# x turned between two slabs, its scaling cut in halves, and the decays copied by two engines, at the beginning of a mixer

**Profile.** The page is one execution under the profiler, slowest core; times in us unless marked ns, Lnnn a source line. Parts: engine busy times, 40 slices in busy tenths (PEclk is TensorE's granted clock), DMA queues, the critical chain, the costliest instruction groups (busy, mean ns, idle before and its releaser), DMA issues.

```text
span 2844.3 us, 42630 instructions
## 1 busy us (share of the span) xinstructions
PE 2685.4 (94%) x15459; PEld 2262.1 (80%) x15459; DVE 1921.4 (68%) x2167; ACT 1543.6 (54%) x1580; POOL 180.8 (6%) x209
## 2 busy tenths in 40 slices
PE   5999998999999999989999999999999999999997
PEld 3666887777777777768897987799897979877996
DVE  3444667999999999975686465645456874656554
ACT  3333546878888787854555443444335564534342
POOL 0000010000000000000082000000000820000000
PEclk9999998999999999999999999999999999999999
DMA  7344538999999999954343015444543430154444
GB/s 272 131 166 183 194 118 337 392 385 385 388 379 389 385 390 380 392 224 173 124 162 136 1 67 205 180 178 159 190 154 143 149 142 7 68 192 186 158 174 185
DMA packets 80079, 613.23 MB, mean 216 GB/s; under 512 B 16053, under 2 KB 21749, under 8 KB 24889
## 3 DMA queue, kind: packets, MB, share of 16 engines
q1 hardware_dynamic: 79928, 611.18, 56.2%
HBM read 610.10 MB, written 1.05 MB: 215 GB/s over the span
## 4 chain that ended last, share of the span: by engine, by line
issue 46%; PE 34%; DVE 8%; POOL 5%; ACT 4%; DMA 2%; POOLq 0%; DVEq 0%; ACTq 0%; SPq 0%
PE psum_scalar L1771 5%; PE psum_scalar L1772 5%; DVE weight_slabs_rounded L1730 3%; PE psum_vector L548 3%; PE psum_vector L550 2%; PE psum_vector L549 2%; POOL arena L3393 2%; PE psum_scalar L575 2%; ACT arena_rounded L1719 2%; PE psum_scalar L548 2%; PE psum_vector L1744 2%; PE psum_scalar L549 2%; PE psum_scalar L550 2%; POOL arena L3396 2%; DMA weight_slabs<-in_mixer_slabs 1%
## 5 line engine op out<-in xcount | busy, mean ns | idle before, releaser
L2143 DVE TENSOR_TENSOR weight_slabs_rounded<-weight_slabs,arena_rounded 128x2048 fp32r<-128x2048 f32 x208 | 477.8, 2307 | 366.8 <-ACT arena_rounded L2140 306.9
L2140 ACT ACTIVATE arena_rounded<-weight_slabs 128x2048 fp32r<-128x2048 f32 x208 | 396.1, 1913 | 395.4 <-PE psum_vector L550 236.7
L548 PE MATMUL psum_scalar<-arena_rounded,arena_rounded 128*128 128x256 f32 (+1 forms) x1456 | 474.7, 326 | 29.0 <-DVE weight_slabs_rounded L2143 15.2
L548 PE MATMUL psum_vector<-arena_rounded,arena_rounded 128*128 128x512 f32 (+3 forms) x1264 | 458.8, 363 | 20.2 <-DVE weight_slabs_rounded L2143 20.1
L1730 DVE TENSOR_TENSOR weight_slabs_rounded<-weight_slabs,arena_rounded 128x2048 fp32r<-128x2048 f32 x195 | 437.8, 2287 | 19.1 <-ACT arena_rounded L1719 11.2
L1719 ACT ACTIVATE arena_rounded<-weight_slabs 128x2048 fp32r<-128x2048 f32 x195 | 367.9, 1910 | 52.7 <-PE psum_scalar L1772 23.1
L550 PE MATMUL psum_vector<-arena_rounded,arena_rounded 128*128 128x512 f32 (+1 forms) x896 | 349.9, 391 | 0.0
L549 PE MATMUL psum_vector<-weight_slabs_rounded,arena_rounded 128*128 128x512 f32 x880 | 345.5, 393 | 0.0
L548 PEld LDWEIGHTS psum_scalar<-arena_rounded,arena_rounded 128*128 128x128 f32 x1456 | 280.7, 193 | 62.2 <-issue 24.7
L1771 PE MATMUL psum_scalar<-arena_rounded,arena_rounded 128*128 128x512 f32 x768 | 310.3, 404 | 19.8 <-DVE weight_slabs_rounded L1730 12.0
L548 PEld LDWEIGHTS psum_vector<-arena_rounded,arena_rounded 128*128 128x128 f32 (+2 forms) x1264 | 238.7, 189 | 62.4 <-DVE weight_slabs_rounded L2143 26.5
(11 more groups left out here) (487 smaller groups left out, 4414.8 us busy)
## 6 DMA issues: line engine op xcount, KB each, us to landing
weight_slabs<-in_layer_slabs SPq DMA_DIRECT2D x103, 2048.0 KB, 7.8
weight_slabs<-in_expert_slabs SPq DMA_DIRECT2D x195, 1024.0 KB, 8.0
arena<-in_expert_slabs SPq DMA_DIRECT2D x96, 1024.0 KB, 7.8
weight_slabs<-in_mixer_slabs SPq DMA_DIRECT2D x32, 2048.0 KB, 7.8
weight_slabs<-in_layer_slabs SPq DMA_DIRECT2D x6, 1024.0 KB, 5.5
arena<-in_mem SPq DMA_DIRECT2D x3, 1024.0 KB, 11.8
arena<-in_b_gate SPq DMA_DIRECT2D x6, 512.0 KB, 8.4
constants<-in_constants SPq DMA_DIRECT2D x1, 1043.5 KB, 9.5
```

Of the source, the lines that this page charges most:

```text
L548: pe.matmul(out, left[0], right[0], start=start, stop=False)
L2140: e.activation(fr(high), low, ACT.Copy).then_inc(S("weights_high"), 1)
L2143: e.tensor_tensor(fr(low), low, fr(high).bitcast(F32), ALU.subtract).then_inc(S("weights_split"), 1)
```

**Timings so far.**

- three executions: 2846.0, 2844.61, 2837.52 us
- median: 2844.61 us
- the profiled execution: 2846.07 us, span 2844.3 us
- TensorE (PE) matmul busy: 2685.4 us (94%)
- VectorE (DVE) busy: 1921.4 us (68%)
- ScalarE (ACT) busy: 1543.6 us (54%)

**Reference program.**

```python
mod_x = (silu(c) @ w_mod + b_mod)[:, None, :]        # 1024 -> 6 * 1024; the same for c_ctx
h_x = rms_norm(x, g_norm1) * (1.0 + sc1) + sh1       # 256 x 1024
h_c = rms_norm(ctx, g_norm1) * (1.0 + csc1) + csh1   # 256 x 1024
parts_x, parts_c = split_cols(h_x @ w_in), split_cols(h_c @ w_in)
...
la = [log_sigmoid(lr @ w_gate2[d] + b_gate2[d]) / 16 for d, lr in enumerate((lr_f, lr_b))]
...                                                  # attention scan, gating, merge, experts, second block
```

**Modification.** TensorE now turns x and the context after the first modulation slab, and takes the second slab and the row of vectors after that. The high part and the remainder of slab 4's first half are made ahead of x's scaling (on VectorE, between the two halves of that scaling). x's scaling and remainders are made in two halves of four chunks, each with a signal of its own, and the first projection waits for one half at a time. The forward decays stay in ring V and the backward ones go to ring A, copied by ScalarE; VectorE splits the next half slab after its copies rather than ahead of them.

```diff
@@ -157,12 +157,12 @@
     return t
 
 
-MIX_V, MIX_A = 138, 77
+MIX_V, MIX_A = 134, 81
 MOE_V, MOE_A, MOE_STEP = 6, 8, 8
 LAY_V, LAY_A = 132, 162
 LAY_DVE, LAY_ACT = 370, 96
 MEMORY_BANKS = 4
-MEMORY_AT = 63
+MEMORY_AT = 67
 LAY_USED = 36
 
 
@@ -637,18 +637,18 @@
 
             pe.wait_ge(S("silu_c"), 1)
             pe.wait_ge(S("strip_set"), 1)
-            for m_ in range(2):
-                mod_product(m_)
+            mod_product(0)
             pe.wait_ge(S("constants_in"), 16)
-            pe.wait_ge(S("vectors_in"), 96)
-            b = V.open()
-            V.close(pe.transpose(b[:, 0:96], vrow[0:96, :], ident[0:96, 0:96]))
             pe.wait_ge(S("xn_ready"), 1)
             for k in range(KC):
                 bank = A.open()
                 for j in range(2 * NT):
                     mm = pe.transpose(bank[:, j * P:(j + 1) * P], xn[:, j, k * P:(k + 1) * P], ident)
                 A.close(mm)
+            mod_product(1)
+            pe.wait_ge(S("vectors_in"), 96)
+            b = V.open()
+            V.close(pe.transpose(b[:, 0:96], vrow[0:96, :], ident[0:96, 0:96]))
             for m_ in range(2):
                 mod_apply(m_)
             for m_ in range(2, 4):
@@ -662,7 +662,7 @@
                                   part_of(w, slice(None), k), start=i + k == 0, stop=i == 1 and k == 3)
                 return mm
 
-            def project(ring, inputs, between=None):
+            def project(ring, inputs, between=None, halves=None):
 
 
                 nonlocal n_slab
@@ -682,6 +682,8 @@
                 else:
                     banks, w = [ring.open() for _ in range(NT)], []
                     for i in range(2):
+                        if halves is not None:
+                            pe.wait_ge(halves, i + 1)
                         w.append(half())
                         for t in range(NT):
                             mm = half_product(banks[t], inputs[0], w[i], i, t)
@@ -698,8 +700,7 @@
                 used_by(ring)
                 used(ring)
 
-            pe.wait_ge(S("h_ready"), 1)
-            project(A, (hx, hc), lambda: pe.wait_ge(S("h_ready"), 2))
+            project(A, (hx, hc), lambda: pe.wait_ge(S("h_ready"), 3), S("h_ready"))
             bank = V.open()
             for i, h in enumerate((hx, hc)):
                 for k in range(KC):
@@ -710,11 +711,10 @@
             pe.wait_ge(S("lr_ready"), 1)
             pe.wait_ge(S("small_weights_in"), SMALL_WEIGHTS)
             for t in range(NT):
-                banks = [V.open() for _ in range(4)]
                 for i in range(2):
-                    for d in range(2):
+                    for d, ring in enumerate((V, A)):
                         rows = decay_rows(i, d, 17)
-                        V.close(pe.matmul(banks[2 * i + d], lrT[rows, t * P:(t + 1) * P], w2[rows, :], start=True, stop=True))
+                        ring.close(pe.matmul(ring.open(), lrT[rows, t * P:(t + 1) * P], w2[rows, :], start=True, stop=True))
             mod_apply(4)
             project(A, (hx, hc))
             mod_product(5)
@@ -977,18 +977,20 @@
                 A.give(e.activation(turned_rows[:, k, :], A.take(), ACT.Copy))
             A.given()
             e.sem_inc(S("rows_turned"), 1)
+            weights.upto(mix_first(4))
             e.wait_ge(S("gain1_ready"), 1)
 
-            def modulated(row, whole):
-                for k in range(KC):
+            def modulated(row, whole, chunks):
+                for k in chunks:
                     step.go(e.activation(whole[:, k, :], turned_rows[:, k, row * T:(row + 1) * T], ACT.Identity,
                                          bias=modT[:, k, row:row + 1], scale=gain[:, row, k:k + 1]))
                 step.sync()
                 e.sem_inc(S("h_whole"), 1)
 
-            modulated(0, hx_whole)
+            modulated(0, hx_whole, range(0, 4))
+            modulated(0, hx_whole, range(4, KC))
             weights.upto(mix_first(4) + 1)
-            modulated(1, hc_whole)
+            modulated(1, hc_whole, range(KC))
             e.wait_ge(S("small_weights_in"), SMALL_WEIGHTS)
             step(e.activation(fr(wlr_high), wlr, ACT.Copy))
             e.sem_inc(S("h_whole"), 1)
@@ -1010,6 +1012,10 @@
                 copies(dsts[3:])
 
             both_inputs(4, [kx[:, t, :] for t in range(NT)] + [kc[:, t, :] for t in range(NT)])
+            for t in range(NT):
+                copies([la[:, t, BANK:2 * BANK] for la in (lax, lac)])
+            A.given()
+            e.sem_inc(S("la_by_scalar"), 1)
             for i, la in ((1, lac), (0, lax)):
 
                 e.wait_ge(S("abs_ready"), 2 - i)
@@ -1265,19 +1271,29 @@
             e.sem_inc(S("gain1_ready"), 1)
             e.wait_ge(S("rows_turned"), 1)
 
-            def modulated(row, pair, whole):
-                for k in range(KC):
-                    step.go(ts(pair[0][:, k, :], turned_rows[:, k, row * T:(row + 1) * T], gain[:, row, k:k + 1],
+            def modulated(row, high, chunks):
+                for k in chunks:
+                    step.go(ts(high[:, k, :], turned_rows[:, k, row * T:(row + 1) * T], gain[:, row, k:k + 1],
                                modT[:, k, row:row + 1], ALU.mult, ALU.add))
                 step.sync()
-                e.wait_ge(S("h_whole"), row + 1)
-                step(tt(pair[1], whole, pair[0].bitcast(F32), ALU.subtract))
-
-            modulated(0, hx, hx_whole)
+
+            def rests(nth, pair, whole, chunks):
+                e.wait_ge(S("h_whole"), nth)
+                cells = slice(chunks.start, chunks.stop)
+                step(tt(pair[1][:, cells], whole[:, cells], pair[0][:, cells].bitcast(F32), ALU.subtract))
+
+            first, second = range(0, 4), range(4, KC)
+            modulated(0, hx[0], first)
+            weights.upto(mix_first(4))
+            rests(1, hx, hx_whole, first)
+            e.sem_inc(S("h_ready"), 1)
+            modulated(0, hx[0], second)
+            rests(2, hx, hx_whole, second)
             e.sem_inc(S("h_ready"), 1)
             weights.upto(mix_first(4) + 1)
-            modulated(1, hc, hc_whole)
-            e.wait_ge(S("h_whole"), 3)
+            modulated(1, hc[0], range(KC))
+            rests(3, hc, hc_whole, range(KC))
+            e.wait_ge(S("h_whole"), 4)
             step(tt(fr(wlr), wlr, fr(wlr_high).bitcast(F32), ALU.subtract))
             e.sem_inc(S("h_ready"), 1)
             weights.until(4, 0)
@@ -1292,12 +1308,12 @@
             step.sync()
             e.sem_inc(S("lr_ready"), 1)
             mod_copy(4)
-            weights.until(4)
             for t in range(NT):
                 for la in (lax, lac):
-                    for d in range(2):
-                        V.give(e.tensor_copy(la[:, t, d * BANK:(d + 1) * BANK], V.take()))
+                    V.give(e.tensor_copy(la[:, t, 0:BANK], V.take()))
             V.given()
+            weights.until(4)
+            e.wait_ge(S("la_by_scalar"), 1)
             for i, la in ((1, lac), (0, lax)):
                 step(stt(tmp, la, -1.0, la, ALU.mult, ALU.max))
                 e.sem_inc(S("abs_ready"), 1)
```

**After the run.** New time over old: 0.9985, so close to no change.

The changed kernel takes 2838.34 us (median of 20 executions, 2836.25 to 2841.68), the kernel before 2843.43 us in the same comparison (20 executions, 2837.52 to 2850.58). The ratio is 0.9985, with a 95% interval of 0.9979 to 0.9991: faster by 0.15%, which is about 4.3 us by the ratio and 5.1 us by the medians. The profiled execution of the changed kernel took 2838.92 us.

The account below looks back on a forecast made before the run. TensorE's waits, first for x's rounded parts, later for the decays' copies, were taken to bound the kernel where the change acts. Terms 1 + 1.4, less up to 2, were summed as one to three microseconds gained: 2842 us, between 2833 and 2849.

Parts of the forecast that it names:

- its own terms, 1 and 1.4, less up to 2: First projection gains 1 us, decays 1.4, less up to 2 at the second projection's banks; stated as one to three.
- the 2 us allowed: Second projection: TensorE, waiting for a bank, may lose 2 us of clock again.
- an early start of x does not carry over: First projection: context waits for small weights released by a DMA at 57.64 us, starting near 59 against 61.85.
- the size of that term, 1 us: First projection: TensorE idles some 4 us before the context, loses 2 us at half clock; about 1 us remains of six.
- turning x between the slabs: First projection: turning x fills the wait for slab 1 and brings the gain vector some 2 us forward.
- turning x first would release slab 1's buffer: Slower case: slab 1 released a microsecond later, small transfers with it, both new waits drop the clock; 2849 us.
- the decays' chain, 1.4 us: Decays: copies fall from 16 to 8, a 2.28 us split moves in; absolute value 1 to 1.5 us earlier.
- TensorE then waits for a bank and loses clock: Second projection: TensorE arrives 5 us earlier, waits that long for ScalarE's chain, and may lose 2 us of clock.

Follow-up runs that it names:

- the first part alone: The changed kernel with the decays again made into ring V and copied by VectorE as before; 2839.5 us, ratio 0.9991 to the kernel before.

**Why the forecast held, and which of its steps did not.**

The measured gain is 0.15% (ratio 0.9985, interval 0.9979 to 0.9991; 2838.34 us against 2843.43, which is 4.3 us by the ratio). The prediction said 2842 us, between 2833 and 2849, and a change within 0.3%, which came true; but a range of 16 us would have held a much larger error. 2842 us is 2.6 us below the 2844.61 us of the three executions that it was counted from, against a measured 4.3. Its sum, one to three microseconds, was too small (its own terms, 1 and 1.4, less up to 2, give 0.4 to 2.4): both gains were taken too low, and that the loss behind them came out near the 2 us allowed is in part luck, as both movements that make it up were larger than forecast.

**What the gain is made of.** About half is the first projection: x's products start at 44.03 us instead of 48.64, and the context's follow at 58.93, so that the low-rank columns are ready 2.58 us earlier. The last copy of the second projection's results, at 114.70 us in the kernel before, serves as a mark for what is left. With this part alone the mark stood 2.79 us earlier and the kernel took 2839.5 us against 2842.26. The other part is the decays: VectorE copies four banks instead of eight and waits 0.43 us for TensorE instead of 2.22, which brings the absolute value 4.2 us nearer to the low-rank copies. With the decays alone the mark stood 2.28 us earlier; that kernel's time, 2840.58 us, did not stand clear of no change. The sum, 5.07 us, agrees within a microsecond with 4.72 for the whole change.

**Right: an early start of x does not carry over.** The prediction said that the context's products would still wait for the small weights, which a DMA releases at 57.6 us, and start near 59. They did, at 58.93: x's products began 4.61 us earlier, and only 2.6 us of that is left. ScalarE waited on a count that included the router's weights and bias, issued behind slabs 5 and 6. With those two transfers counted apart, the rounding went from 57.59 to 50.56 us, TensorE's wait there, 1.45 us, was gone, and the low-rank copies came 1.33 us earlier. The Trainium skill, DMA: Bandwidth & Descriptors, section Queues, rings and completion order, says that on each DMA engine the descriptors of one issuing row are consumed in ring order. The trace agrees as far as it goes: the router's bias, issued at 43.88 us behind the slabs, ended the wait at 57.59.

**Wrong: the size of that term, 1 us.** The prediction let x start at 42 to 43 us, end near 55, wait 4 us and lose 2 us to a lowered clock. Slab 4's first half can't be rounded before the slab has arrived, at 38.28 us, so the start was 44.03, x ended near 57.5, and TensorE stood idle for 1.45 us, after which the granted clock was still 1.00. The later start cost nothing, as it only shortened the wait. The term is 2.6 us.

**A step without effect: turning x between the slabs.** The prediction counted on a gain vector some 2 us earlier, and the profile has it 2.7 us earlier, but slab 4 arrives later still: VectorE, with half of x scaled, stood idle 1.94 us until the slab's half was rounded. With x turned after both slabs again, x's products started at 44.16 us and the kernel took 2837.89 us, ratio 0.9985, as with the whole change. In that profile the gain vector was only 0.9 us later than in the changed kernel's; the other 1.7 us lie in slab 1's product, which took 1.92 us there and 3.61 us in the profile of the kernel before, on the same order of work. Even a gain vector 2.7 us later would, by an estimate from these rows, move x's start by 0.7 us and be lost in the 1.45 us of idle time before the context. The prediction feared that turning x first would release slab 1's buffer, and so slab 4's transfer, a microsecond later. That happened (it is issued at 26.87 us instead of 25.84) and had no effect: the router's transfers are issued at the same time as before, within 0.06 us, and the small weights were rounded at 57.59 us instead of 57.64.

**Wrong: the decays' chain, 1.4 us.** The prediction counted the copies as 16 and 8, where there are 8 and 4, and charged the split of a half slab (2.28 us) to the new chain. That split had been in the same chain before, ahead of the copies; moving it behind them costs nothing. From VectorE's copy of the modulation rows to the absolute value it takes 5.85 us instead of 10.03. Together with the first part, this lets ScalarE free the second projection's banks at 101.15 us instead of 108.24, 7.1 us earlier.

**Right in kind, wrong in size: TensorE then waits for a bank and loses clock.** ScalarE first has to end two chains of exponential and logarithm, and only then empties the two banks of x, one of which the context's second tile needs. The prediction had TensorE come to that point 5 us earlier and wait about as long. It came 10.6 us earlier: to the 2.6 us of the first projection and the waits of the decays, of which the longest was 3.45 us, comes the clock behind them. From 80 to 92 us the granted clock was 0.65 before and is 1.00 now, 0.72 with the first part alone and 1.00 with the decays alone. The prediction put nothing down for that clock. As the bank came free only 7.1 us earlier, the wait grew from 0.33 to 3.83 us, and TensorE then worked at half clock to about 107 us; of 7.1 us, 4.7 are left behind the projection. With the two banks emptied between the chains the wait was gone, the clock stayed at 1.00, the mark came 6.06 us earlier and the kernel took 2835.07 us (ratio 0.997, 0.9959 to 0.9981). The same order of copies in the kernel before, where the wait is 0.33 us, gave nothing (ratio 1.0003, 0.9993 to 1.0013). The Trainium skill, ScalarE: Activation LUTs, section What ACT_TABLE_LOAD costs, gives about 1283 ns for a table load; the traces agree, with 1.28 us for each load between exponential and logarithm, and these loads are part of the chain that TensorE waits for.

**What to carry to other kernels.**

Before an earlier start is counted as a gain, look at the arrival of every input of the next two steps, transfers included: here x started 4.6 us sooner, 2.6 us of it were left at the low-rank columns, and counting apart two transfers that the step did not read brought 1.3 us more. When a wait goes, count the clock that it cost as well: the producer can then come much earlier than the wait alone says. Ask which buffer it will meet full, and whether the engine that empties it has long work queued first; here two copies moved ahead of that work brought about as much again as the whole change. An operation that only changes its place within one engine's chain does not add to the chain.

**What the runs showed of the hardware.**

TensorE's granted clock was still 1.00 after idle times of 1.45 us (the changed kernel) and 2.25 us (x turned after both slabs) before the context's products. After 3.83 us (the changed kernel's wait for a bank) it was 0.50 for about 5 us of work, and after the 3.45 us of the decays in the kernel before it was 0.50 as well. The fall is not seen in the idle stretch itself: from 98 to 100 us the row still says 1.00 with no matmul running.

The clock also fell where no idle time shows. From 160 to 170 us, with TensorE busy for 10.00 of 10 us in all three profiles, it was 0.83 before and after the change and 1.00 with the first part alone. By an estimate from these shares that is 1.7 us between profiles, in a stretch that none of the edits touches.
